# Interleaving the two output blocks of a matmul unit

## The chip, the cores and the metric

The kernel runs on one core of a Trainium2 chip. The metric is the device time of one execution in microseconds, taken as the median of several runs. TensorE multiplies a stationary operand (weights, loaded by an instruction of its own) with a moving operand and adds the product into a bank of PSUM; VectorE, ScalarE and GpSimd do the element-wise work; SyncE issues most of the transfers.

## The reference, cut to what matters

One inference step of a decoder layer for 272 prompt positions (16 meta tokens and 256 new ones) and 64 sample positions (8 sequences of 8), model width 2048, all in float32:

```
xn = rmsnorm(x, g_mix);  z = xn @ w_in + b_in              # 2048 -> 11272 columns
h = mlstm(q, k, v, gates)                                  # 4 heads, 256 x 256 states
y_b = zb * causal_conv(zc * zu)
merged = sigmoid(zga) * (h_a @ p_a) + sigmoid(zgb) * (y_b @ p_b)
x = x + merged @ w_o
u = relu(rmsnorm(x, g_ffn) @ w_up);  x = x + (u * u) @ w_down   # 2048 -> 8192 -> 2048
y = rmsnorm(x, g_final)
```

Most of the arithmetic is in the products of activations with the weight matrices w_in, p_a, p_b, w_o, w_up and w_down. The mLSTM's and the convolution's new states are outputs too.

## The kernel before

Activations are kept transposed, model rows on the partitions and positions along the free axis: `x_high[:, k, :]` is the k-th block of 128 rows for up to 336 positions. Each float32 operand is split into a high and a low part, and a product is made of three: high weights with high activations, high with low, and low with high.

The work is cut into **units**. A unit is 512 rows (UK = 4 blocks of 128) by 256 columns (GC, that is GB = 2 output blocks of 128) of one weight matrix. Its 512 KB arrive by DMA in one of four ring slots (`raw`). ScalarE copies them to `w_high` (L648), VectorE subtracts that from the raw weights into `w_low` (L1006), and TensorE multiplies. In both split tensors a row of 256 columns has a pitch of 272 elements (WPITCH), and the weights are written from the same column `c0` from which the moving operand is read (0, 14 or 16, by the stage). The activations' pitch is 336 elements (T).

In a unit TensorE makes 3 parts × 4 row blocks × 2 output blocks = 24 products, each with its own weight load. All 12 products of one output block add into one PSUM bank, `acc[:, b, :]`, and the two output blocks have neighbouring banks. A group of output columns takes four units (two in p_a and p_b) and then is evacuated by VectorE, while the next group adds into another pair of banks. TensorE waits for `low_done` before a unit and counts `unit_used` up with its last product; the splits of the unit that comes four later wait for that count, and the evacuation of a finished group waits for it too. The products' source line in the profile is the helper `product`, L1545.

The order of the work on TensorE is written out by hand: the first tokens' transposes and the first units, the convolution branch (322 columns), four heads (320 and 336 columns, with the mLSTM's small products put between units), the merge, w_o, and then four chunks of up and down products (320 columns). Two places have orders of their own: `first_unit`, which works through its half units as the data arrive (rows 0 and 1 of block 0, then of block 1, then the same with the next part), and `last_group`, whose last unit calls `blocks` for one output block at a time. `gates` makes 32 products of 336 columns with a narrow weight matrix `gate_w_split`, whose rows have a pitch of 128 elements; for each row it takes `x_high` and then `x_low` with the same weights.

Of the kernel before, what the change touches and what calls it, by code (L numbers as in the profile page):

```python
# [43 lines left out]
def build(nc, x_prompt, x_sample, state_C, state_n, state_m, state_conv, meta, g_mix, w_in, b_in,  # L44
# [77 lines left out]
    with ExitStack() as ctx:  # L122
# [3 lines left out]
        def tile(stack, name, shape, dt=F32):  # L126
            return stack.enter_context(nc.sbuf_tensor(name, shape, dt))
# [3 lines left out]
        wh = tile(ctx, "w_high", [P, RING, UK, WPITCH], F32R)  # L131
        wl = tile(ctx, "w_low", [P, RING, UK, WPITCH], F32R)
# [1410 lines left out]
        def _(pe):  # L1543
            def product(out, lhsT, rhs, start=True, stop=True):
                return pe.matmul(out, lhsT, rhs, start=start, stop=stop)  # L1545
# [56 lines left out]
            def blocks(s, acc, rh, rl, kb, c0, first, last, ks=range(UK), bs=range(GB)):  # L1602

                w, n = s % RING, acc.shape[2]
                for b in bs:
                    for i, (wt, mt) in enumerate(((wh, rh), (wh, rl), (wl, rh))):
                        for k in ks:
                            c = c0 + P * b
                            ins = product(acc[:, b, :], wt[:, w, k, c:c + P], mt[:, kb + k, c0:c0 + n],
                                          start=first and i == 0 and k == 0, stop=last and i == 2 and k == UK - 1)  # L1610
                return ins

            def unit(base, s, acc, rh, rl, kb, c0, first, last):

                pe.wait_ge(low_done, RING + base + s + 1)
                blocks(s, acc, rh, rl, kb, c0, first, last).then_inc(unit_used, 1)
# [87 lines left out]
            with pe.Fori(0, H) as h:  # L1704
                for p in range(UH):
                    g, u, base = ORDER[p], PART[p], U_HEAD + UH * h
                    if g == G_C:
# [5 lines left out]
                        for k in range(NB // 2):  # L1713
                            b = NB // 2 * (u // GB) + k
# [76 lines left out]
                    if 19 <= p < 23:  # L1791

                        i = p - 19
# [93 lines left out]
            def last_group():  # L1887

                c, jj = NCH - 1, NMG // 2 - 1
                for pair in range(2):  # L1890
                    pe.wait_ge(evacuated, G_FF + 2 * NMG * c + NMG + 2 * jj + pair + 1)
                    for u in range(NU - pair):
                        pe.wait_ge(s_ul, 1 + NMG * c + 2 * u + 2)
                        unit(U_FF + UCH * c + 4 * NMG + 8 * jj, 4 * pair + u, ACC[pair][:, :, 0:TO], uh, ul,
                             UK * u, T0, u == 0, u == NU - 1)
                pe.wait_ge(s_ul, 1 + NMG * c + 2 * NU)
                pe.wait_ge(low_done, RING + U_FF + UCH * c + 4 * NMG + 8 * jj + 8)
                for b in range(GB):
                    blocks(7, ACC[1][:, :, 0:TO], uh, ul, UK * (NU - 1), T0, False, True,
                           bs=(b,)).then_inc(s_lastb, 1)  # L1900
# [58 lines left out]
```

## Time and profile before

| | |
|---|---|
| median of 3 runs | 1792.75 us (1792.57 to 1793.18) |
| profiled execution, its own time | 1793.28 us |
| its span, first to last instruction | 1791.5 us |
| TensorE busy | 1779.5 us (99%), 12561 products |
| VectorE busy | 948.4 us (53%) |
| ScalarE busy | 707.6 us (39%) |
| DMA, mean rate | 163 GB/s |
| granted TensorE clock, mean | 0.999 |

The span is what the profile shows; the time has 1.8 us more around it. PE is TensorE's matmuls and PEld its weight loads, which overlap them. Products are pipelined: a product's duration is how long it is in flight, and successive ones overlap, so the busy time of a group can be far less than count times duration. How fast the engine goes is read from the distance between starts.

### The profile page before, as it was taken

The page shows a single profiled execution, that of the slowest core. Times are in us where ns is not written, and L with a number is a line of the kernel's source. Part 1 is how long each engine was busy: PE and PEld are TensorE (multiplying, and loading weights), DVE is VectorE, ACT ScalarE, POOL GpSimd, SP SyncE. Part 2 cuts the span into 40 slices and gives each one's busy share as a digit, 9 for nine tenths or more (in the row PEclk, how much of TensorE's full clock was granted, in tenths as well). Part 3 has the DMA queues.
Part 4 walks back from the last instruction along what each step waited for, and adds up shares of the span by engine and source line. Part 5 has one row for each costly group of instructions (what it writes and reads, how often), then busy time and mean ns, then how long its engine had stood idle before and what let it go on. Part 6 is the DMA issues. An engine that isn't in the chain of part 4 may idle for free.

```text
span 1791.5 us, 33625 instructions
## 1 busy us (share of the span) xinstructions
PE 1779.5 (99%) x12561; PEld 1776.1 (99%) x12561; DVE 948.4 (53%) x1078; ACT 707.6 (39%) x863; POOL 41.5 (2%) x87
## 2 busy tenths in 40 slices
PE   8999999999999999999999999999999999999998
PEld 8999999999999999999999999999999999999998
DVE  6666657565654444445565544455445544455543
ACT  6345454545433333334443333333333333333443
POOL 2001000000000000000000000000000000000000
PEclk9999999999999999999999999999999999999999
DMA  8546667686655455545445444544444544454442
GB/s 236 148 117 204 187 208 204 200 222 197 181 174 156 143 161 154 151 153 163 153 143 163 155 155 155 156 152 153 156 155 146 161 155 153 154 158 157 141 162 96
DMA packets 293652, 292.86 MB, mean 163 GB/s; under 512 B 10742, under 2 KB 291222, under 8 KB 293608
## 3 DMA queue, kind: packets, MB, share of 16 engines
q1 hardware_dynamic: 282260, 282.12, 51.9%
q10 hardware_dynamic: 11044, 9.81, 1.6%
q8 instruction: 29, 0.48, 0.1%
q0 software_dynamic: 304, 0.34, 0.1%
q14 instruction: 15, 0.12, 0.0%
HBM read 280.05 MB, written 12.17 MB: 163 GB/s over the span
## 4 chain that ended last, share of the span: by engine, by line
PE 99%; DMA 0%; SPq 0%; ACT 0%; issue 0%; ACTq 0%
PE ps L1545 97%; PE ps L1883 0%; DMA raw<-in_w_in_dram 0%; PE ps L1567 0%; PE ps L1700 0%; PE ps L1701 0%; PE ps L1770 0%; PE ps L1772 0%; SPq L417 0%; PE ps L1763 0%; SPq L419 0%; PE ps L1764 0%; PE ps L1766 0%; PE ps L1751 0%; PE ps L1818 0%
## 5 line engine op out<-in xcount | busy, mean ns | idle before, releaser
L1006 DVE TENSOR_TENSOR w_low<-raw,w_high 128x1024 fp32r<-128x1024 f32 x511 | 619.1, 1224 | 555.6 <-ACT w_high L648 552.5
L648 ACT ACTIVATE w_high<-raw 128x1024 fp32r<-128x1024 f32 x511 | 532.1, 1056 | 634.7 <-PE ps L1545 626.5
L1545 PE MATMUL ps<-x_high,w_high 128*128 128x320 f32 (+2 forms) x2432 | 448.9, 306 | 0.0
L1545 PE MATMUL ps<-x_low,w_high 128*128 128x320 f32 (+2 forms) x2432 | 447.3, 306 | 0.0
L1545 PE MATMUL ps<-x_high,w_low 128*128 128x320 f32 (+2 forms) x2432 | 447.1, 306 | 0.0
L1545 PEld LDWEIGHTS ps<-x_low,w_high 128*128 128x128 f32 x2432 | 375.7, 188 | 0.0
L1545 PEld LDWEIGHTS ps<-x_high,w_low 128*128 128x128 f32 x2432 | 375.2, 188 | 0.0
L1545 PEld LDWEIGHTS ps<-x_high,w_high 128*128 128x128 f32 x2432 | 374.3, 188 | 0.9 <-issue 0.3
L1545 PE MATMUL ps<-u_high,w_high 128*128 128x320 f32 x1024 | 186.6, 304 | 0.0
L1545 PE MATMUL ps<-u_low,w_high 128*128 128x320 f32 x1024 | 186.6, 304 | 0.0
L1545 PE MATMUL ps<-u_high,w_low 128*128 128x320 f32 x1024 | 186.6, 304 | 0.0
L1545 PEld LDWEIGHTS ps<-u_high,w_high 128*128 128x128 f32 x1024 | 156.8, 188 | 0.0
L1545 PEld LDWEIGHTS ps<-u_low,w_high 128*128 128x128 f32 x1024 | 156.8, 188 | 0.0
L1545 PEld LDWEIGHTS ps<-u_high,w_low 128*128 128x128 f32 x1024 | 156.8, 188 | 0.0
L938 ACT ACTIVATE u_high<-u_squared 128x640 f32 (+1 forms) x32 | 23.6, 739 | 137.4 <-DVE u_squared L1471 137.4
L1545 PE MATMUL ps<-merged_high,w_high 128*128 128x320 f32 x256 | 46.7, 304 | 0.0
L1545 PE MATMUL ps<-merged_low,w_high 128*128 128x320 f32 x256 | 46.7, 304 | 0.0
L1545 PE MATMUL ps<-merged_high,w_low 128*128 128x320 f32 x256 | 46.7, 304 | 0.0
L1508 DVE TENSOR_TENSOR x_T<-ps,x_T 128x640 f32 (+1 forms) x31 | 25.6, 825 | 38.4 <-PE ps L1545 38.4
L1466 DVE SCALAR_TENSOR_TENSOR u_relu<-ps,r_bc 128x640 f32<-128x640 f32 x32 | 26.4, 825 | 36.8 <-PE ps L1545 36.8
L1473 DVE TENSOR_TENSOR u_low<-u_squared,u_high 128x640 f32 (+1 forms) x32 | 26.4, 826 | 34.0 <-ACT u_high L938 34.0
L1545 PEld LDWEIGHTS ps<-merged_high,w_high 128*128 128x128 f32 x256 | 39.2, 188 | 0.0
(317 smaller groups left out, 1053.2 us busy)
## 6 DMA issues: line engine op xcount, KB each, us to landing
raw<-in_w_in_dram SPq DMA_DIRECT2D x175, 512.0 KB, 3.9
raw<-in_w_up_dram SPq DMA_DIRECT2D x128, 512.0 KB, 3.8
raw<-in_w_down_dram SPq DMA_DIRECT2D x128, 512.0 KB, 3.4
raw<-in_w_o_dram SPq DMA_DIRECT2D x32, 512.0 KB, 3.6
C_state<-in_state_mlstm_C_dram SPq DMA_DIRECT2D x16, 512.0 KB, 7.0
raw<-in_state_mlstm_C_dram SPq DMA_DIRECT2D x16, 512.0 KB, 4.2
out_dram<-C_state ACTq DMA_DIRECT2D x8, 1024.0 KB, 8.6
raw<-in_p_a_dram SPq DMA_DIRECT2D x16, 512.0 KB, 4.5
```

The source lines that it names most:

```text
L648: a.activation(wh[:, s % RING, :, w0:w0 + GC], raw[:, s % RING], ACT.Copy).then_inc(high_done, 1)
L938: a.activation(uh[:, ds(GB * j, GB), T0:T], uq[:], ACT.Copy).then_inc(s_uh, 1)
L1006: v.tensor_tensor(wl[:, s % RING, :, w0:w0 + GC], raw[:, s % RING], wh[:, s % RING, :, w0:w0 + GC].bitcast(F32), ALU.subtract).then_inc(lo ...
L1466: v.scalar_tensor_tensor(ur[:], ACC[pair][:, :, 0:TO], 0.0, scale_u, ALU.max, ALU.mult) \
L1473: v.tensor_tensor(ul[:, ds(GB * j, GB), T0:T], uq[:], uh[:, ds(GB * j, GB), T0:T].bitcast(F32), ALU.subtract).then_inc(s_ul, 1)
L1508: v.tensor_tensor(x2, ACC[pair][:, :, 0:TO], x2, ALU.add).then_inc(evacuated, 1)
L1545: return pe.matmul(out, lhsT, rhs, start=start, stop=stop)
```

## The change

The three loops of a unit change their nesting. Before, the output block is outermost: 12 products for block 0, then 12 for block 1. After, it is innermost: for each part and each row block one product for block 0 and one for block 1. The two have the same moving operand, different weights and different banks.

```diff
             def blocks(s, acc, rh, rl, kb, c0, first, last, ks=range(UK), bs=range(GB)):
 
                 w, n = s % RING, acc.shape[2]
-                for b in bs:
-                    for i, (wt, mt) in enumerate(((wh, rh), (wh, rl), (wl, rh))):
-                        for k in ks:
+                for i, (wt, mt) in enumerate(((wh, rh), (wh, rl), (wl, rh))):
+                    for k in ks:
+                        for b in bs:
                             c = c0 + P * b
                             ins = product(acc[:, b, :], wt[:, w, k, c:c + P], mt[:, kb + k, c0:c0 + n],
                                           start=first and i == 0 and k == 0, stop=last and i == 2 and k == UK - 1)
```

The waits, the signals, the number of instructions and their operands stay; only the order of the 24 products differs.

## Rows read from the trace of the kernel before

**Rows 1.** The page: span, busy time by engine, chain by line.
```profile
span 1791.5 us, 33625 instructions
PE 1779.5 (99%) x12561; PEld 1776.1 (99%) x12561; DVE 948.4 (53%) x1078; ACT 707.6 (39%) x863; POOL 41.5 (2%) x87
PE ps L1545 97%; PE ps L1883 0%; DMA raw<-in_w_in_dram 0%; PE ps L1567 0%; PE ps L1700 0%; PE ps L1701 0%; PE ps L1770 0%; PE ps L1772 0%; SPq L417 0%; PE ps L1763 0%; SPq L419 0%; PE ps L1764 0%; PE ps L1766 0%; PE ps L1751 0%; PE ps L1818 0%
```

**Rows 2.** Waits of TensorE: us in total, times, longest.
```profile
PE ps L1567 <- ACT x_T L667: 2.1, 1, 2.1
PE ps L1553 <- POOL ident L542: 1.6, 1, 1.6
PE ps L1567 <- DMA x_tok<-in_meta_tokens_dram: 0.8, 1, 0.8
```

**Rows 3.** The chain in order of time, longest piece: start, us, what.
```profile
484.70 1292.60 PE ps L1545 x9122
```

**Rows 4.** Two stages: busy us (instructions) by engine, PEclk, DMA.
```profile
core 0: us, PE busy (x) PEld busy (x) DVE busy (x) ACT busy (x) POOL busy (x), PEclk, DMA share, GB/s
135.00:485.00 350.00, 350.00 (x2495) 348.77 (x2495) 217.29 (x297) 172.43 (x249) 27.87 (x43) 1.00 0.68 201
485.00:1777.00 1292.00, 1292.00 (x9120) 1291.84 (x9119) 638.24 (x608) 462.20 (x503) 1.08 (x2) 1.00 0.49 153
```

**Rows 5.** Products by form: count, busy us, mean ns of one, idle.
```profile
L1545 PE MATMUL ps<-u_high,w_high 128*128 128x320 f32 x1024 | 186.6, 304 | 0.0
...
L1545 PE MATMUL ps<-x_low,w_high 128*128 128x336 f32 x256 | 48.5, 311 | 0.0
...
L1545 PE MATMUL ps<-x_low,gate_w_split 128*128 128x336 f32 x16 | 4.9, 317 | 0.0
```

**Rows 6.** Timeline of TensorE, w_o: start us, us, instruction.
```profile
902.77 0.73 PE L1545 MATMUL ps<-merged_high,w_high 128*128 128x320 f32 x4
903.34 0.73 PE L1545 MATMUL ps<-merged_low,w_high 128*128 128x320 f32 x4
903.91 0.73 PE L1545 MATMUL ps<-merged_high,w_low 128*128 128x320 f32 x4
904.48 0.73 PE L1545 MATMUL ps<-merged_high,w_high 128*128 128x320 f32 x4
905.04 0.73 PE L1545 MATMUL ps<-merged_low,w_high 128*128 128x320 f32 x4
905.61 0.73 PE L1545 MATMUL ps<-merged_high,w_low 128*128 128x320 f32 x4
906.17 0.73 PE L1545 MATMUL ps<-x_high,w_high 128*128 128x320 f32 x4
```

**Rows 7.** Timeline, 336 columns in a head; five groups of four apart.
```profile
174.95 0.76 PE L1545 MATMUL ps<-x_high,w_high 128*128 128x336 f32 x4
...
177.91 0.76 PE L1545 MATMUL ps<-x_high,w_low 128*128 128x336 f32 x4
```

**Rows 8.** Timeline, eight transposes into two banks in turn, and what follows.
```profile
170.55 0.27 PE L1700 MATMUL ps<-ident,k_T 128*128 128x128 f32 x1
170.66 0.27 PE L1701 MATMUL ps<-ident,k_T 128*120 128x128 f32 x1
...
171.42 0.38 PE L1545 MATMUL ps<-q_T,k_T 128*128 128x256 f32 x1
```

**Rows 9.** Timeline, products of 256 columns and what follows each stretch.
```profile
202.92 0.64 PE L1545 MATMUL ps<-v_stack,kw_masked 120*128 120x256 f32 x4
203.40 0.75 PE L1545 MATMUL ps<-x_high,w_high 128*128 128x320 f32 x4
...
190.11 0.28 PE L1545 MATMUL ps<-w_high,q_masked 128*128 128x256 f32 x1
...
192.01 0.73 PE L1545 MATMUL ps<-x_high,w_high 128*128 128x320 f32 x4
```

**Rows 10.** Timeline, first of the 32 gate products, and what follows them.
```profile
101.04 0.31 PE L1545 MATMUL ps<-x_high,gate_w_split 128*128 128x336 f32 x1
...
105.98 0.75 PE L1545 MATMUL ps<-x_high,w_high 128*128 128x322 f32 x4
```

**Rows 11.** Timeline, 322 columns: the first unit, then an ordinary one's last part.
```profile
10.04 0.76 PE L1545 MATMUL ps<-x_low,w_high 128*128 128x322 f32 x4
10.64 0.76 PE L1545 MATMUL ps<-x_high,w_low 128*128 128x322 f32 x4
...
133.86 0.76 PE L1545 MATMUL ps<-x_high,w_low 128*128 128x322 f32 x4
```

**Rows 12.** Timeline, 320 columns, a unit in a head.
```profile
212.39 0.74 PE L1545 MATMUL ps<-x_high,w_low 128*128 128x320 f32 x4
...
214.13 0.74 PE L1545 MATMUL ps<-x_high,w_low 128*128 128x320 f32 x4
```

## The prediction

> **What bounds the kernel now.** I read the page's busy shares first, then who waits, then the chain, then the products' own pace.
>
> TensorE is busy 99% of the span, and its matmuls at one line of the code are 97% of the chain that ended last [rows 1]. TensorE itself waits three times, 4.5 us together, all in the first microseconds [rows 2]; all other engines wait for it. From 484.70 us on, one single piece of chain 1292.60 us long is products alone [rows 3]. VectorE and ScalarE are busy about half of that stretch and less, and the granted clock is 1.00, the higher level of 2.4 GHz, in both big stages [rows 4]. So no transfer, no evacuation and no split sets the time: what counts is the **pace**, the distance from one product's start to the next. In the rows on durations, 304 ns is how long one product is in flight, not its share of the time [rows 5]; the pace comes from starts. In [rows 6], 24 products of 320 columns take 906.17 − 902.77 = 3.40 us, 141.7 ns each; over the long stage it is 1292 us / 9120 = 141.7 ns [rows 4]. The same from 336-column products is (177.91 − 174.95) / 20 = 148.0 ns [rows 7]. The 16 extra columns cost about 6.3 to 6.7 ns, one column per cycle at 2.4 GHz, so 320 columns are 133.3 ns and some **8.3 ns per product are fixed**.
>
> **The change part by part.** No instruction is added or removed. A unit is still 24 products with 24 weight loads (both counts 12561 in [rows 1]), its one wait for the splits stands ahead of all of them and its one signal on the last. So buffers come free, splits and DMAs start, and evacuations are released at the same place: zero, and this holds even without cover, since nothing was moved past a wait. The two special orders, the first unit's and the last unit's (one block at a time), keep theirs. The number of reordered products: 432 units × 24 = 10368 of 320 columns less the last 24; 32 × 24 = 768 of 322 less the first unit's 24; 768 of 336. Together 10344 + 744 + 768 = **11856**. One nanosecond on each is 11.9 us, so the measurement's grain of about 0.2% (3.6 us) is 0.3 ns per product.
>
> *Two banks in turn.* Before, the bank changes after every 12th product. In [rows 6] a unit has one change in its middle and one at its end, and each group of four starts 0.56 to 0.57 us after the one before, with or without a change. A change of bank costs nothing, and going on in the same bank costs nothing that a change would save. Transposes written alternately into two banks also run evenly, (171.42 − 170.55) / 8 = 109 ns each [rows 8]. I take 0.
>
> *The shared moving operand.* Each product still reads it. The nearest rows are four products whose pairs share it (two stationary blocks each): (203.40 − 202.92) / 4 = 120 ns; sixteen of the same width that don't: (192.01 − 190.11) / 16 = 119 ns [rows 9]. No saving; I take 0.
>
> *Which weights are loaded while which columns stream.* This is the part that I think decides. Now, while product (k, block) streams row k of the activations, the weights of row k + 1 of the same block are loaded, and only that. The code's pitches are 272 and 336 elements, 17 and 21 times 16, and both operands start at the same column offset: the row being loaded lies, modulo 64 elements, always one step of 16 beyond the row being streamed. After the change every second load is of the *same* row k (second block, 128 elements on, which is 0 modulo 64) and every other one of row k + 1: the relation alternates 0, 1, 0, 1. What the trace shows when that relation isn't constant:
> - The gate products: 336 columns like [rows 7], but their weights lie at a pitch of 128 elements, so the relation walks. 32 of them take 105.98 − 101.04 = 4.94 us, 154.4 ns each, **6 ns over** the 148 ns of [rows 7], and they never settle [rows 10]. Their flight time too is 317 ns against 311 [rows 5].
> - The first unit runs rows 2, 3 of block 0, then rows 2, 3 of block 1, so the relation alternates: (10.64 − 10.04) / 4 = 150 ns, against (133.86 − 105.98) / 188 = 148.3 ns for the same shape in the ordinary order: **1.7 ns over** [rows 10, 11].
> - The ordinary order itself has a second rhythm: after one disturbance in the heads a whole unit goes at (214.13 − 212.39) / 12 = 145.0 ns with the shape that otherwise needs 141.7: **3.3 ns over** [rows 12]. So a product's pace depends on how its load and its stream fall in time, and a rhythm once caught is kept.
>
> So bounds for this term: 0 from below (141.7 is the floor wherever 320 columns run), 6 ns from above (the gates). An alternating relation is nearest to the first unit; the shape is nearest to the second rhythm. I take the middle of these two, 2.5 ns.
>
> The Trainium skill, page "TensorE: Matmul & The Clock Gate", section "Step-by-step: what each phase is for", says otherwise: TensorE reads SBUF through two independent ports, and loading the next weights takes no bandwidth from the running matmul. By that rule the sum would be 0 and the time 1793 us. The gate rows, 6 ns over the same shape elsewhere, don't sit well with it.
>
> **Sum.** 11856 × 2.5 ns = 29.6 us. The profiled execution took 1793.28 us (span 1791.5 and 1.8 around it), which gives 1822.9; it lies 0.5 us above the median of 1792.75, so for the median I say **1822 us**.
>
> **Rivals.**
> 1. *No change.* Every rhythm falls back to 141.7 ns: load and stream find the same phase whatever rows they read. For it: nine thousand products run without one deviation, over tensors at many places [rows 4]; disturbances after a break die out in some ten products. Against it: the gates don't settle in 32. Then 1793 us, within 1 us. This is what the rule of the two ports gives.
> 2. *Disturbed throughout*, as in the gates: 11856 × 6 ns = 71 us, 1864 us. For it: the same kind of varying relation. Against it: a period of two can lock, as in [rows 11].
> 3. *Faster.* The fixed 8.3 ns belongs to adding into one bank twice running, or to fetching a new moving operand, and goes where the bank changes or the operand stays. It would give 11856 × 8.3 ns = 98 us, 1694 us, and a third of that 1760. It decides as soon as 0.3 ns per product are saved. Against it: the bank changes in [rows 6] and the shared pairs in [rows 9] save nothing, and no stretch of 320 columns runs under 141.7.
> 4. *The clock.* The bank changes twelve times as often, and the granted clock falls back now and then. Each 1% of the time spent at 1.2 instead of 2.4 GHz would cost about 1% more, 18 us. Against it: the granted clock is 1.00 over both big stages, with a bank change every 12 products and no wait between products [rows 4]. The same page of the Trainium skill, section "A second HAM failure mode: psum-queue depth-cycling", warns of this: cycling through PSUM banks in each iteration let the clock swing in a kernel measured there. No row here shows such a swing.
>
> **How the numbers follow.** No change 0.40. A steady rhythm of 1.7 to 3.3 ns more 0.40, disturbed throughout 0.14, the clock 0.01: slower 0.55 together, which is the forecast. Faster 0.05. The likeliest one's own range is 1793 + 11856 × (1.7 to 3.3 ns) = 1813 to 1832. The range must take in no change below; above it leaves out the gate-like case and faster, 0.2 together, but half of what lies between the second rhythm and the gates is kept (4.8 ns, 57 us): 1790 to 1850.
>
> **What would show it.** The count of instructions and TensorE's three waits must stay, whatever the time. In the long stage the pace of the products is the whole answer: 141.7 ns says rival 1; a mean of 143 to 145, with starts in a rhythm of two and a flight time above 304 ns, says the forecast; 147 and more without a rhythm says rival 2; under 141.4 says rival 3; a granted clock under 1 says rival 4. The gates, which the change leaves alone, should stay at 154. What would make me wrong: that the relation of rows is not what disturbs the gates (they also load the same weights twice and take turns between two moving tensors), so that the new order settles like the old.

## The result, and the profile after

The changed kernel takes 1821.5 us (median of 3, 1821.4 to 1821.72) against 1792.75 us: ratio 1.0159 (95% interval 1.0145 to 1.0173), slower by 28.75 us. The forecast was 1822.

First the page of the changed kernel, span and busy time:

```profile
span 1820.0 us, 33625 instructions
PE 1808.5 (99%) x12561; PEld 1805.1 (99%) x12561; DVE 948.5 (52%) x1078; ACT 706.8 (39%) x863; POOL 41.8 (2%) x87
```

The same instructions and products as in [rows 1]; the span is 28.5 us longer and TensorE is busy for 29.0 us more. The waits of TensorE (us in total, times, longest):

```profile
PE ps L1567 <- ACT x_T L667: 1.8, 1, 1.8
PE ps L1553 <- POOL ident L542: 1.6, 1, 1.6
PE ps L1567 <- DMA x_tok<-in_meta_tokens_dram: 0.7, 1, 0.7
```

The same three as in [rows 2], 4.1 us together: no new wait. So the lost time must lie inside the stretches in which TensorE works without a break. The longest piece of the chain (start, us, what), and below it the two big stages as busy time by engine with the granted clock (the 1.00):

```profile
490.53 1315.30 PE ps L1545 x9122
```

```profile
135.00:485.00 350.00, 350.00 (x2457) 348.96 (x2457) 213.37 (x292) 167.46 (x243) 27.87 (x43) 1.00 0.68 200
485.00:1777.00 1292.00, 1292.00 (x8964) 1291.66 (x8963) 632.21 (x601) 457.46 (x496) 1.08 (x2) 1.00 0.49 152
```

The piece has 9122 products before and after. It took 1292.60 us [rows 3] and takes 1315.30: 141.70 and 144.19 ns per product, **2.49 ns more on each**. That is 22.7 of the 28.5 us; the other 5.8 had been lost when the piece began (490.53 against 484.70). In 1292 us there is now room for 8964 products where there was room for 9120 [rows 4]. The granted clock is 1.00 in both stages, the 2.4 GHz level, as before.

TensorE's timeline in w_o (start, us, instruction), and below it 336 and 322 columns:

```profile
903.26 1.32 PE L1545 MATMUL ps<-merged_low,w_high 128*128 128x320 f32 x8
904.42 1.32 PE L1545 MATMUL ps<-merged_high,w_low 128*128 128x320 f32 x8
905.57 1.32 PE L1545 MATMUL ps<-merged_high,w_high 128*128 128x320 f32 x8
906.73 1.31 PE L1545 MATMUL ps<-merged_low,w_high 128*128 128x320 f32 x8
```

```profile
106.09 1.34 PE L1545 MATMUL ps<-x_high,w_high 128*128 128x322 f32 x8
...
133.53 1.36 PE L1545 MATMUL ps<-x_high,w_low 128*128 128x322 f32 x8
...
150.92 1.38 PE L1545 MATMUL ps<-x_low,w_high 128*128 128x336 f32 x8
...
170.37 1.38 PE L1545 MATMUL ps<-x_high,w_low 128*128 128x336 f32 x8
```

Groups are now of eight, since both blocks have the same operands by name. Eight products take 1.15 to 1.16 us, where two groups of four took 1.13 to 1.14 [rows 6]. Within a group the single starts lie 143 to 144 and 145 ns apart in turn. Over the stretches shown, the 322-column products go at 27.44 us / 184 = 149.1 ns (148.3 before, [rows 10, 11]) and those of 336 columns at 19.45 us / 128 = 152.0 ns (148.0 before, [rows 7]). These are stretches that run evenly; parts of the heads were slower already before the change, so the price there can't be had from them. Added up over every start in the two traces up to the long piece, the 768 products of 336 columns lost 2.5 us (3.2 ns each), the 744 of 322 columns 0.5 us (0.7 ns each) and the 1250 of 320 columns 3.2 us (2.5 ns each), while the first unit, which waits for its data, took 0.4 us less: together the 5.8 us.

By form (count, busy us, mean ns of one, idle):

```profile
L1545 PE MATMUL ps<-u_high,w_high 128*128 128x320 f32 x1024 | 168.6, 306 | 0.0
```

A product is in flight for 306 ns, not 304 [rows 5], yet the group's busy time *fell* from 186.6 to 168.6 us. This is the trap in that view: eight products of a group now overlap one another where four did before, so less of the overlap is counted twice. Whoever compares busy times by form reads an improvement; the starts tell the truth.

Two places inside the changed kernel are a control. The gates, which the change leaves alone, and the last unit, which calls `blocks` for one output block at a time and so keeps its old order:

```profile
101.15 0.32 PE L1545 MATMUL ps<-x_high,gate_w_split 128*128 128x336 f32 x1
```

```profile
1802.26 0.73 PE L1545 MATMUL ps<-u_high,w_high 128*128 128x320 f32 x4
...
1805.10 0.73 PE L1545 MATMUL ps<-u_high,w_low 128*128 128x320 f32 x4
```

The gates end where the row at 106.09 begins: 4.94 us / 32 = 154.4 ns, as in [rows 10]. The last unit's 20 products take 1805.10 − 1802.26 = 2.84 us, 142 ns each: the old order has its old pace at once, in the same execution.

### The profile page after: what moved, and what is told of

It reads as the page before. It is cut to its first block, busy times and chain, and to the rows that moved or that the text cites. A ratio compares the mean times of both kernels' runs of the same rounds, so it can differ in the third digit from the quotient of the medians.

```text
span 1820.0 us, 33625 instructions
## 1 busy us (share of the span) xinstructions
PE 1808.5 (99%) x12561; PEld 1805.1 (99%) x12561; DVE 948.5 (52%) x1078; ACT 706.8 (39%) x863; POOL 41.8 (2%) x87
## 4 chain that ended last, share of the span: by engine, by line
PE 99%; DMA 0%; SPq 0%; ACT 0%; issue 0%; ACTq 0%
PE ps L1545 97%; PE ps L1883 0%; DMA raw<-in_w_in_dram 0%; PE ps L1567 0%; PE ps L1700 0%; PE ps L1701 0%; PE ps L1770 0%; PE ps L1772 0%; SPq L417 0%; PE ps L1763 0%; SPq L419 0%; PE ps L1764 0%; PE ps L1766 0%; PE ps L1818 0%; PE ps L1751 0%
## 5 line engine op out<-in xcount | busy, mean ns | idle before, releaser
L1545 PE MATMUL ps<-x_high,w_high 128*128 128x320 f32 (+2 forms) x2432 | 405.4, 308 | 0.0
L1545 PE MATMUL ps<-x_low,w_high 128*128 128x320 f32 (+2 forms) x2432 | 403.9, 308 | 0.0
L1545 PE MATMUL ps<-x_high,w_low 128*128 128x320 f32 (+2 forms) x2432 | 403.7, 308 | 0.0
L1545 PEld LDWEIGHTS ps<-x_low,w_high 128*128 128x128 f32 x2432 | 367.6, 188 | 0.0
L1545 PEld LDWEIGHTS ps<-x_high,w_low 128*128 128x128 f32 x2432 | 367.5, 188 | 0.0
L1545 PEld LDWEIGHTS ps<-x_high,w_high 128*128 128x128 f32 x2432 | 366.3, 188 | 0.9 <-issue 0.3
L1545 PE MATMUL ps<-u_high,w_low 128*128 128x320 f32 x1024 | 168.6, 306 | 0.0
L1545 PE MATMUL ps<-u_low,w_high 128*128 128x320 f32 x1024 | 168.6, 306 | 0.0
L1545 PE MATMUL ps<-u_high,w_high 128*128 128x320 f32 x1024 | 168.6, 306 | 0.0
L1545 PE MATMUL ps<-merged_high,w_low 128*128 128x320 f32 x256 | 42.1, 306 | 0.0
```

## The experiments

The change does three things at a time: consecutive products go to two banks in turn; they share the moving operand; and the place of the weights being loaded, against the row being streamed, alternates. Below, **own** is where a product's weights begin beyond the columns that it streams itself, and **load** is where the next product's weights begin beyond the columns that are streaming while they are loaded. Both are counted in steps of 16 elements, modulo four steps (64 elements). In the built programs the split weights and all tensors that are streamed against them begin at the same place modulo 64 elements, so the pitches and offsets in the code give both numbers. Before: own 0, load 1. After: own 0, load 0 and 1 in turn. All ratios are to the kernel before on the same chip, with 95% intervals.

### 1. Banks alone, order alone, pitch alone

**e1_banks_only**: the old order, but every product goes to the other bank than the one before.

```diff
-                            ins = product(acc[:, b, :], ...)
+                            out = m % 2 if len(bs) == GB else b
+                            ins = product(acc[:, out, :], ...)
+                            m += 1
```

> The order of the products, of their weights and of their moving operands is that of the kernel before; only the bank into which each adds alternates (so the sums of the two output blocks are mixed up, and the output isn't the reference's). Rows theory (what counts is which row of weights is loaded while which row of activations streams): pace 141.7 ns per product of 320 columns, about 1793 us. Banks theory (two banks in turn cost 2.5 ns per product): 144.2 ns, about 1821 us. Sharing theory (the same moving operand twice running costs it): 1793 us.

1793.03 us, ratio 1.0001 (0.9991 to 1.0011). The longest piece of its chain:

```profile
484.58 1290.91 PE ps L1545 x9110
```

141.70 ns per product, and the granted clock is 1.00 over the long stage. Alternating between two banks costs nothing and saves nothing.

**e2_order_only**: the new order, but the bank changes once, in the middle of the unit.

```diff
-                            ins = product(acc[:, b, :], ...)
+                            out = m // 12 if len(bs) == GB else b
+                            ins = product(acc[:, out, :], ...)
+                            m += 1
```

> The order of the products, weights and moving operands is that of the changed kernel, but the first 12 products of a unit add into the first bank and the last 12 into the second, as before the change (the sums are mixed up, the output isn't the reference's). Rows theory: 144.2 ns per product of 320 columns, about 1821 us. Banks theory: 141.7 ns, 1793 us. Sharing theory: 144.2 ns, 1821 us.

1822.15 us, ratio 1.0163 (1.0146 to 1.018), the chain's piece:

```profile
491.32 1315.30 PE ps L1545 x9122
```

To the last digit the time of the changed kernel's piece. With e1 this settles the banks: the order in which operands are read makes the whole difference.

**e7_after336**: the changed kernel with the weights' pitch at 336 elements instead of 272, which leaves own and load as they are (21 steps and 17 steps are both 1 modulo 4). It is the base of the kernels below that move the weights by other amounts; a smaller scratch area for transfers makes room.

```diff
-WPITCH = GC + 16
+WPITCH = 336
...
-    nc = bacc.Bacc("TRN2", target_bir_lowering=False, num_devices=1)
+    nc = bacc.Bacc("TRN2", target_bir_lowering=False, num_devices=1,
+                   dynamic_dma_scratch_size=8192)
```

> The changed order with the pitch of 336 elements alone, the second block right behind the first: the relation alternates between 0 and 1 step as in the changed kernel. All three theories: 144.2 ns per product of 320 columns, about 1821 us; if the pitch or the smaller scratch area that makes room for it had an effect of its own, it shows here.

1821.46 us, ratio 1.0161 (1.0144 to 1.0178), the chain's piece:

```profile
490.36 1313.61 PE ps L1545 x9110
```

144.19 ns per product, as in the changed kernel: in the new order neither the pitch itself nor the scratch area changes anything.

**e3_even_step**: the same, with the second block's weights 16 elements further on. Now the load is *always* one step ahead, as in the kernel before; if a load alternating between 0 and 1 were all, the old pace would come back.

```diff
+GAP, SHIFT = 16, 0
...
-                            c = c0 + P * b
+                            c = c0 + SHIFT + (P + GAP) * b
```

> The changed order, banks in turn and shared moving operand included; only the place of the weights changes: a pitch of 336 elements for 272, and the second block of 128 columns starts 16 elements later, so that the row loaded lies modulo 64 elements one step of 16 beyond the row streamed at every product, as in the kernel before. Rows theory: the pace falls back to 141.7 ns, 1793 us (1791 to 1797). Banks theory and sharing theory: 144.2 ns, 1821 us.

1853.88 us, ratio 1.034 (1.0323 to 1.0358): slower still. The chain's piece, and the flight times of one group of products (shortest, median, longest):

```profile
492.56 1345.65 PE ps L1562 x9122
```

```profile
L1562 PE MATMUL ps<-u_high,w_high x1024: 306/308/314, 1045.2 to 1836.8; 128*128 128x320 f32 x171
```

The pace is 147.5 ns (1345.65 us / 9122). My narrow criterion, that a load constantly one step ahead is enough, fell here. What the edit also changes is *own*: 0 for the first block, 1 for the second.

### 2. Only the weights' place, in the old order; and another row

These keep the order of the kernel before and move only the weights in SBUF.

**e4_pitch288**: pitch 288, 18 steps. Within four rows own walks 0, 1, 2, 3 and load 2, 3, 0, 1.

```diff
-WPITCH = GC + 16
+WPITCH = 288
...
-    nc = bacc.Bacc("TRN2", target_bir_lowering=False, num_devices=1)
+    nc = bacc.Bacc("TRN2", target_bir_lowering=False, num_devices=1,
+                   dynamic_dma_scratch_size=14336)
```

> The order of the kernel before, weights at a pitch of 288 elements (18 steps of 16) for 272 (17): the loaded row's place against the streamed one's walks 2, 3, 0, 1 modulo four steps from product to product; the streamed rows still go on by one step each. Load-against-stream theory: slower, 143 to 148 ns per product of 320 columns, 1806 to 1865 us. Stream-step theory (the step from one streamed row to the next counts: one step before, none where the operand is shared) and sharing theory (the identical operand read twice): 141.7 ns, 1793 us.

1847.66 us, ratio 1.0305 (1.0288 to 1.0322), the chain's piece:

```profile
493.49 1338.14 PE ps L1545 x9122
```

146.69 ns per product.

**e5_same_residue** and **e6_two_steps**: pitch 336 with the smaller scratch area of e7, all weights shifted by 48 and by 16 elements.

```diff
-WPITCH = GC + 16
+WPITCH = 336
+GAP, SHIFT = 0, 48      # e6_two_steps: 16
...
-                            c = c0 + P * b
+                            c = c0 + SHIFT + (P + GAP) * b
```

> The order of the kernel before, pitch 336, all weights moved by 48 elements (three steps): the loaded row lies constantly 0 steps, modulo four, from the streamed one, instead of constantly 1. Load-against-stream theory, in the form that a constant relation settles whatever it is: 141.7 ns, 1793 us; in the form that 1 is the good value: 144 ns and more, 1821 us and more. Stream-step and sharing theories: 141.7 ns, 1793 us.

> As the run with 48 elements, with 16: the loaded row lies constantly 2 steps from the streamed one. Constant-relation form: 141.7 ns, 1793 us; good-value form: 144 ns or more, 1821 us or more; stream-step and sharing theories: 1793 us.

1846.43 us, ratio 1.0298 (1.028 to 1.0315), and 1819.45 us, ratio 1.0148 (1.0131 to 1.0165). The chains' pieces, of e5 and of e6:

```profile
492.63 1338.14 PE ps L1562 x9122
```

```profile
490.81 1312.83 PE ps L1562 x9122
```

146.69 and 143.92 ns. This is the plainest reading of the study. The instructions, their order, their banks and the moving operands are those of the kernel before. Only the place of the weights differs (the pitch of 336 and the scratch area too, which cost nothing in the new order (e7); the old order was not run with these two alone, but e5 and e6 share them and still differ by 2.8 ns): 16 elements further on, and TensorE needs 2.2 ns more per product; 48 elements, 5.0 ns more. Here too the relations are constant from product to product, so "constant" isn't what makes 141.7.

**e8_other_row**: the changed kernel, but in three of four units of the stages of 320 and 336 columns (one of two in p_a and p_b) the second block's products stream the row four further back. That is another row at the same place modulo 64 elements (4 × 336 = 21 × 64), so consecutive products no longer share their moving operand there.

```diff
-                            ins = product(acc[:, b, :], wt[:, w, k, c:c + P], mt[:, kb + k, c0:c0 + n],
+                            row = kb + k - (4 if b == 1 and kb and c0 != TZ0 else 0)
+                            ins = product(acc[:, b, :], wt[:, w, k, c:c + P], mt[:, row, c0:c0 + n],
```

> The changed order, but in three of four units of the 320 and 336 column stages the product of the second block streams the row four further down (the same place modulo 64 elements, other data; the output isn't the reference's), so that no operand is shared there. Sharing theory in its literal form (the identical operand twice costs): these units go at 141.7 ns, the others at 144.2, about 1800 us. Load-against-stream and stream-step theories, which know places modulo 64 elements only: 144.2 ns throughout, about 1821 us.

1821.82 us, ratio 1.0162 (1.0145 to 1.0179), the chain's piece:

```profile
490.68 1315.30 PE ps L1545 x9122
```

Again the changed kernel's time to the last digit. That the two products read the *same* row neither saves nor costs anything; what e8 leaves as it was, and what then carries the effect, is the row's place modulo 64 elements.

### 3. The gates, the reversed rows, more shifts

**e10_gates**: the kernel before with the gates alone changed: their weights get own 0 and load 1, by a pitch of 144 and an offset of 16 (`gate_w_split` begins one step before the other tensors), and all `x_high` rows come before all `x_low` rows.

```diff
-            gws = tile(st, "gate_w_split", [P, KB, P], F32R)
+            gws_all = tile(st, "gate_w_split", [P, KB, P + 16], F32R)
+            gws = gws_all[:, :, 16:16 + P]
...
+                for part, x in enumerate((xh, xl)):
+                    for k in range(KB):
+                        ins = product(M[3][:, 0:T], gws[:, k, :], x[:, k, :], ...)
```

> The kernel before; only the 32 gate products change: rows of weights at a pitch of 144 elements for 128 and 16 columns further on, and all 16 rows with x_high, then all with x_low, so that the loaded row lies one step ahead of the streamed one at every product, as in the ordinary units. Load-against-stream theory: the gates' pace falls from 154.4 to 148.5 ns, their stretch from 4.94 to 4.75 us, the total by 0.2 us, which can't be measured. If the gates are slow for another reason (a narrow weight matrix, one bank): 154 ns.

One run, 1792.57 us. TensorE's timeline:

```profile
100.54 2.62 PE L1546 MATMUL ps<-x_high,gate_w_split 128*128 128x336 f32 x16
102.99 2.54 PE L1546 MATMUL ps<-x_low,gate_w_split 128*128 128x336 f32 x16
105.37 0.75 PE L1546 MATMUL ps<-x_high,w_high 128*128 128x322 f32 x4
```

The first 16 take 2.45 us, 153 ns each, the second 16 take 2.38 us, 149 ns; in the trace's single starts the pace settles at 148 to 149 after 13 products, which is that of the same shape elsewhere (148.0, [rows 7]). In [rows 10] it never settled in 32. So the gates' 154 ns came from their order and placement, which this edit moves together; the saving of 0.1 us is too small to see in the time.

**e9_reversed**: the old order with the row blocks counted down, 3 to 0. Own stays 0; the next row loaded lies one step *behind*, load 3.

```diff
-                        for k in ks:
+                        for k in reversed(ks):
...
```

> The kernel before with the four row blocks of each part taken from the last to the first: all places stay, each product's weights lie as before against its own activations (0 steps), but the row being loaded is one step behind the streamed one (3 modulo four) instead of one ahead (1). If what counts is where the loaded row lies against the one that streams at the same time: slower, 143 to 148 ns per product of 320 columns, 1806 to 1865 us. If it counts only that each product's own weights and activations lie alike: 141.7 ns, 1793 us.

1829.48 us, ratio 1.0203 (1.0186 to 1.022), the chain's piece:

```profile
491.06 1322.94 PE ps L1545 x9122
```

145.03 ns. Own is that of the kernel before; the load's place differs, and with it the direction in which the streamed rows step. Together that is worth 3.3 ns. The single starts lie 141, 149 and 145 ns apart in a rhythm of *three*, although the relation never changes. A rhythm therefore says nothing about which relation alternates.

**e11_three_steps** and **e12_half_step**: as e5, with shifts of 32 and 8 elements.

```diff
-WPITCH = GC + 16
+WPITCH = 336
+GAP, SHIFT = 0, 32      # e12_half_step: 8
```

> As the runs with 48 and 16 elements, with 32: the loaded row lies constantly 3 steps, modulo four, from the streamed one, each product's weights 2 steps from its own activations. Load-against-stream theory: not 141.7 ns but one of the other paces, 143 to 148 ns, 1806 to 1865 us. Constant-relation form: 1793 us, already in doubt.

> The order of the kernel before, pitch 336, weights moved by 8 elements, half a step. Load-against-stream theory: between the pace of no move (141.7 ns) and that of 16 elements (143.9 ns), 1793 to 1820 us; the run with 16 elements had single products at 139 to 140 ns, so a gain of up to 1 ns per product, 1781 us, is possible but not expected. If only whole steps counted: 141.7 ns, 1793 us.

1845.13 us, ratio 1.0291 (1.0274 to 1.0308), and 1854.83 us, ratio 1.0345 (1.0328 to 1.0362). The chains' pieces, of e11 and of e12:

```profile
491.26 1338.13 PE ps L1562 x9122
```

```profile
494.32 1344.64 PE ps L1562 x9122
```

Half a step had been expected between no move and one step, at 141.7 to 143.9 ns. It is slower than both, and than any whole step in this order: the price doesn't simply grow with the distance.

Together (pace: the chain's longest piece over its products):

| kernel | order | own | load | pace, ns | ratio |
|---|---|---|---|---|---|
| before | old | 0 | 1 | 141.70 | 1 |
| e1_banks_only | old, banks in turn | 0 | 1 | 141.70 | 1.0001 |
| e6_two_steps | old | 1 | 2 | 143.92 | 1.0148 |
| after | new | 0 | 0, 1 | 144.19 | 1.0159 |
| e2_order_only | new, one bank change | 0 | 0, 1 | 144.19 | 1.0163 |
| e7_after336 | new, pitch 336 | 0 | 0, 1 | 144.19 | 1.0161 |
| e8_other_row | new, other row | 0 | 0, 1 | 144.19 | 1.0162 |
| e9_reversed | old, rows reversed | 0 | 3 | 145.03 | 1.0203 |
| e11_three_steps | old | 2 | 3 | 146.69 | 1.0291 |
| e5_same_residue | old | 3 | 0 | 146.69 | 1.0298 |
| e4_pitch288 | old | walks | walks | 146.69 | 1.0305 |
| e12_half_step | old | ½ | 1½ | 147.41 | 1.0345 |
| e3_even_step | new | 0, 1 | 1 | 147.52 | 1.034 |

Neither place alone gives the pace. With own at 0, load 1 against 3 differs by 3.3 ns (before, e9); with load at 3, own 0 against 2 differs by 1.7 ns (e9, e11). In e9, though, the streamed rows also step back where they step on in the others. In every kernel here own and the step from one streamed row to the next fix the load together, so the runs can't tell which of the last two counts. In the new order the best pair, own 0 and load 1 throughout, can't be had: if both blocks' weights lie at 0 to the row that they share, the second block's load lies at 0 to that same row while it streams. That last point is argued from the addresses. No placement or order that was tried has a measurable gain over the kernel before.

## Why the prediction was right, step by step

*No instruction, wait or cover changes: zero.* Right: equal counts, and the same three waits at the start.

*Two banks in turn: zero.* Shown by e1 (1.0001) and e2.

*Shared moving operand: zero.* Shown by e8: taking the sharing away in most units moves nothing.

*Which weights are loaded while which columns stream: 2.5 ns, 29.6 us.* The size is right: 2.49 ns in the long piece. By shape, from the starts of all products: 25.9 us on those of 320 columns (22.7 in the piece, 3.2 before it), 2.5 us on those of 336 and 0.5 us on those of 322. That is 28.9 us, where the span grew by 28.5; the first unit's shorter waits are the rest. The step is right in that the order acts through the places of rows and not through banks, sharing or waits: the row's identity is of no account (e8), and moving weights alone moves the pace (e5, e6, e11, e12). That in this change it is the load against the stream, and not the step from one streamed row to the next, is not shown. The signs named for it came: a mean of 143 to 145, a rhythm of two, a flight time above 304 ns.

*But two of the three rows behind the size did not measure what I took them for.* The first unit in [rows 11] counted 1.7 ns over in four products, where the starts' last digit alone is 2.5 ns per product. The single starts bear the reading out, 153 and 147 ns apart in turn, but the relation there is another: rows 2 and 3 take turns, so the load lies one step ahead and one step behind in turn (1 and 3), not 0 and 1. Nor does that relation fix the rhythm. In the changed kernel the same unit, whose order the change leaves alone, gives another figure:

```profile
8.86 0.76 PE L1545 MATMUL ps<-x_high,w_low 128*128 128x322 f32 x4
...
10.64 0.76 PE L1545 MATMUL ps<-x_high,w_low 128*128 128x322 f32 x4
```

1.78 us / 12 = 148.3 ns (148.7 by the single starts), hardly over at all. And the second rhythm in [rows 12] (145.0 ns) arose with own 0 and load 1, so it isn't a price of the relation either. That the middle of the two fell on 2.5 was in good part luck. The third row, the gates, holds up better: e10 brings them to the pace of their shape, though it moves order and place together. The bounds of 0 and 6 ns held for everything that was tried: 0 to 5.8 ns.

*The reason behind it, that a relation which stays constant settles and one which alternates doesn't,* was wrong as put. Constant relations cost 2.2 to 5.7 ns (e6, e9, e11, e5, e12), and a walk costs no more than two of them (e4). What holds is narrower: in a long unbroken stretch the pace depends on the order and on where the weights lie against the streamed rows, and the kernel before stands at the best of those tried. Where the work is broken up, the places aren't all: [rows 12] has 145.0 ns at the places that give 141.7.

*Rivals.* No change (141.7 ns): refuted, and with it what the prediction drew from the rule of the two ports. The Trainium skill, page "TensorE: Matmul & The Clock Gate", section "Step-by-step: what each phase is for", has two independent read ports, and a weight load that takes no read bandwidth from the running matmul. Taken to mean that the two never disturb each other, it would not let the pace change when the weights alone are moved; in e5, e6, e11 and e12 it does, by 2.2 to 5.7 ns. Here the measurement decides. Disturbed as the gates are (147 ns and more): not in the changed kernel, but e3 and e12 went there, at 147.5 and 147.4. Faster through banks or a shared operand: refuted by e1 and e8. The clock: granted 1.00 in both stages, with a bank change at every product.

*Open.* Why some places are slower than others is not shown: no view shows single reads of SBUF. That places repeat after 64 elements is borne out by e7 and e8, where rows moved by multiples of it at no cost; 32 is not enough, since e5 and e6 lie 32 elements apart and differ by 2.8 ns. Own and load were not moved separately over all pairs. It is open too why the paces fall on few values: over 500 products inside the long stage, by their starts, they are 141.67, 144.17, 145.00, 146.67 (e4, e5 and e11 alike) and 147.50 ns, which at 2.4 GHz are 340, 346, 348, 352 and 354 periods; only e6 and e12 lie between. And where does a rhythm come from that the relation doesn't have (e9's three), and how long would one like that of [rows 12] last in an unbroken stretch? In the long stage every kernel keeps one pace from end to end.

## What to carry to other kernels

Where TensorE is busy without a break, read the pace from starts, never from busy or flight time, and treat the order of products and the place of their weights in SBUF as one choice: a reordering or a shift that changes no instruction count and no wait can still move the pace by 1.6 to 4.1% (e6, e3). Before giving up or adopting an order, shift the weights by 16 elements once or twice; it is a cheap test, and it tells in the pace at once. Here no shift gained anything. Don't size such a term from a handful of starts rounded to 10 ns; take a stretch of a hundred products, or leave the bounds wide.

## What was not expected of the hardware

The pace of a 320-column product depends on where in SBUF its weights lie: 141.7 to 147.4 ns (4%) in the same order of instructions, with half a step (8 elements) the worst and one step costing 2.2 ns.

The 8.3 ns beyond the columns that I called fixed aren't a floor for a single product. In e6, whose mean is 143.9, every third product or so starts only 139 to 141 ns after the one before; the others, at 143 to 149, take it back:

```profile
L1562 PE MATMUL ps<-u_high,w_high x1024: 302/307/309, 1029.9 to 1802.2; 128*128 128x320 f32 x171
```

Its shortest flight time, 302 ns, lies below the 304 of [rows 5], and its median above it.

Nor does the same sum hold for every width. For 322 columns it would be 322 / 2.4 + 8.3 = 142.5 ns, and they take 148.3 [rows 11], as much as 336. They begin at column 14, the others at 0 or 16; no run tells whether that or the width is the reason.

How long a disturbance lasts varies. In the last unit of the changed kernel the old pace is back at once; the gates in e10 need 13 products to come to theirs, and the second rhythm in [rows 12] holds to the end of its unit.
